# Compressed attention scores as one 30-column float32r product with split keys, issued among the query products; bias products divided over two waits

**Profiler page.** One profiled execution on the slowest core, in us unless ns is written; L12 is line 12 of the kernel. 1 busy time (PEld: TensorE's weight loads), 2 busy tenths in 40 slices (PEclk: granted clock), 3 DMA queues, 4 the chain that ended last, 5 costly groups with the idle time before them and its releaser, 6 DMA issues.

```text
span 1575.6 us, 21582 instructions
## 1 busy us (share of the span) xinstructions
PE 1534.5 (97%) x8051; PEld 1299.5 (82%) x8051; DVE 1242.1 (79%) x1127; ACT 1028.8 (65%) x971; POOL 27.9 (2%) x39
## 2 busy tenths in 40 slices
PE   7899999999999799999999999999999999999997
PEld 7889999989988688888888888888888888888885
DVE  6864545568686698898898898898898888889886
ACT  5743434356564477777777776787786777777774
POOL 1000000010000100000000000000000000000000
PEclk9999999999999899999999999999999999999999
DMA  9559855555501499999999999999999999999970
GB/s 302 204 126 210 303 183 181 180 153 194 171 28 54 149 343 381 352 353 371 352 353 377 355 344 374 366 344 364 368 342 360 374 348 352 378 348 349 378 286 27
DMA packets 209374, 448.23 MB, mean 284 GB/s; under 512 B 9307, under 2 KB 53691, under 8 KB 209324
## 3 DMA queue, kind: packets, MB, share of 16 engines
q1 hardware_dynamic: 204780, 431.41, 77.4%
q0 software_dynamic: 4112, 15.34, 4.2%
q10 hardware_dynamic: 432, 0.79, 0.2%
HBM read 442.26 MB, written 5.24 MB: 284 GB/s over the span
## 4 chain that ended last, share of the span: by engine, by line
PE 87%; DVE 6%; DMA 3%; ACT 2%; issue 1%; SPq 1%; DVEq 0%; ACTq 0%
PE ps L1579 23%; PE ps L1581 23%; PE ps L1580 23%; PE ps L1608 3%; PE ps L1610 3%; PE ps L1609 3%; DMA raw<-in_ffn_w_gu_dram 2%; PE ps L2069 2%; DVE wlo L988 1%; DMA raw<-in_rg_w_in_dram 1%; ACT whi L594 1%; PE ps L1892 1%; PE ps L1597 1%; PE ps L1953 1%; PE ps L1590 1%
## 5 line engine op out<-in xcount | busy, mean ns | idle before, releaser
L988 DVE TENSOR_TENSOR wlo<-raw,whi 128x2048 fp32r<-128x2048 f32 x409 | 931.8, 2281 | 242.1 <-ACT whi L594 239.7
L594 ACT ACTIVATE whi<-raw 128x2048 fp32r<-128x2048 f32 x409 | 780.0, 1909 | 361.2 <-PE ps L1581 258.4
L1579 PE MATMUL ps<-whi,xeh 128*128 128x512 f32 x896 | 359.1, 401 | 1.6 <-DVE xel L1451 1.6
L1581 PE MATMUL ps<-whi,xel 128*128 128x512 f32 x896 | 354.3, 395 | 0.0
L1580 PE MATMUL ps<-wlo,xeh 128*128 128x512 f32 x896 | 353.9, 395 | 0.0
L1581 PEld LDWEIGHTS ps<-whi,xel 128*128 128x128 f32 x896 | 168.5, 188 | 40.8
L1579 PEld LDWEIGHTS ps<-whi,xeh 128*128 128x128 f32 x896 | 168.4, 188 | 39.5 <-issue 1.8
L1580 PEld LDWEIGHTS ps<-wlo,xeh 128*128 128x128 f32 x896 | 168.6, 188 | 38.0
L1579 PE MATMUL ps<-whi,hth 128*128 128x512 f32 x448 | 178.5, 398 | 0.0
L1608 PE MATMUL ps<-xTh,whi 128*128 128x256 f32 x608 | 174.2, 287 | 3.8 <-DVE xTl L1047 1.5
L1581 PE MATMUL ps<-whi,htl 128*128 128x512 f32 x448 | 177.2, 395 | 0.0
(11 more groups left out here) (303 smaller groups left out, 1493.7 us busy)
## 6 DMA issues: line engine op xcount, KB each, us to landing
raw<-in_moe_w_gu_dram SPq DMA_DIRECT2D x224, 1024.0 KB, 5.3
raw<-in_moe_w_down_dram SPq DMA_DIRECT2D x112, 1024.0 KB, 5.3
raw<-in_ffn_w_gu_dram SPq DMA_DIRECT2D x24, 1024.0 KB, 6.1
raw<-in_ffn_w_down_dram SPq DMA_DIRECT2D x12, 1024.0 KB, 4.9
raw<-in_rg_w_in_dram SPq DMA_DIRECT2D x8, 1024.0 KB, 13.2
raw<-in_ple_w_gate_dram SPq DMA_DIRECT2D x8, 1024.0 KB, 5.0
raw<-in_rg_w_out_dram SPq DMA_DIRECT2D x4, 1024.0 KB, 13.1
raw<-in_nsa_w_q_dram SPq DMA_DIRECT2D x4, 1024.0 KB, 5.3
```

Of the source, the lines that this page charges most:

```text
L594: nc.scalar.activation(whi[:, n % SPL, 0:width], raw[:, n % RAW, 0:width], ACT.Copy)\
L988: v.tensor_tensor(wlo[:, n % SPL, 0:width], raw[:, n % RAW, 0:width], whi[:, n % SPL, 0:width].bitcast(F32), ALU.subtract).then_inc(lo_don ...
L1579: mm(to, sh, mh_, start=start, stop=False)
L1581: return mm(to, sl, mh_, start=False, stop=stop)
```

**Timings so far.**

| what | value |
| --- | --- |
| median of three executions | 1575.65 us |
| the profiled execution, its time | 1577.43 us |
| the profiled execution, its span | 1575.6 us |
| TensorE busy | 1534.5 us (97%) |
| VectorE busy | 1242.1 us (79%) |
| ScalarE busy | 1028.8 us (65%) |
| chain that ended last: TensorE / VectorE / DMA / ScalarE | 87% / 6% / 3% / 2% |
| the dearest group, `wlo` L988, VectorE | 409 instructions, 2281 ns each |

**Task.**

```python
n_cmp = k_cmp.shape[1]
cmp_start = jnp.arange(n_cmp, dtype=jnp.int32) * CMP_STRIDE
dist_c = pos[:, None] - (cmp_start + CMP_BLOCK - 1)[None, :]
bias_c = tbl[rel_bucket(dist_c)].transpose(2, 3, 0, 1)
s_c = jnp.einsum('bsgrd,bcgd->bgrsc', q, k_cmp) + bias_c
p_c = masked_softmax(s_c, dist_c >= 0)
o_cmp = jnp.einsum('bgrsc,bcgd->bsgrd', p_c.astype(dt), v_cmp)
```

**Change tried.**

- `kcd` becomes float32r with 30 columns for each group: 15 rounded keys, then 15 rests (one more VectorE operation). One float32r matmul of 30 columns takes the place of the float32 one of 15, and VectorE adds the two parts in `compressed_logits` (one more operation for each block).
- The scores of head pairs 0 to 3 stand after the third chunk of query products, those of pairs 4 and 5 after the fourth, those of pairs 6 and 7 after the first two `scores`. They go to banks 2 and 3 instead of 5 and 7, and the first two `transposes` wait for `sc_done`.
- In the query stage the splits (`hi_to`, `lo_to`) stop at chunk C_WO; chunk C_WO + 1 is split in halves inside the attention loop (ScalarE after heads 10 and 12, VectorE after 15 and 16), and C_WO + 2 later than before (18 and 20, 23 and 24).
- The first 8 of 23 bias products stand ahead of the recurrent block's output product, the other 15 where all stood. VectorE copies them in two parts (`take_bias`). In the recurrent block VectorE now does `y_of(0)`, `lo_to(9)`, `y_lo(0)`, then the copy, then `inputs_of(1)`.

```diff
@@ -171,7 +171,7 @@
...
         kdl = sb("kdl", [P, 2, G, S], F32R, where=at)
         vn = sb("vn", [P, 2, TB * P], where=at)
-        kcd = sb("kcd", [P, G * NC], where=at)
+        kcd = sb("kcd", [P, G, 2 * NC], F32R, where=at)
         vcb = sb("vcb", [P, G, 4 * DH], where=at)
         q0 = sb("q0", [P, KD, S], F32R, where=at)
...
@@ -835,7 +835,7 @@
...
             nc.scalar.activation(gtT[:, :], ps[0:3 * H, 3, 0:S], ACT.Tanh, scale=0.5).then_inc(gtT_done, 1)
             for m in range(KD):
-                hi_to(C_Q + m // 2 + 3)
+                hi_to(C_Q + min(m // 2 + 3, 5))
                 wait_block(act, q_ps, C_Q, m)
                 for par in range(2):
...
@@ -848,7 +848,8 @@
...
                 if m == 3:
                     act.wait_ge(w2_ps, 1)
-                    nc.scalar.activation(kcd[:, :], ps[:, 0, 0:G * NC], ACT.Copy).then_inc(kcd_done, 1)
+                    nc.scalar.activation(kcd[:, :, 0:NC], ps[:, 0, 0:G * NC].rearrange("p (g c) -> p g c", g=G),
+                                         ACT.Copy).then_inc(kcd_done, 1)
                 if m == 4:
                     warm(ACT.Exp)
...
@@ -885,8 +886,8 @@
...
                 if n in (4, 8):
                     compressed_T(n // 4 - 1)
-                if n in (10, 12):
-                    half_hi(C_WO + 2, n // 2 - 5)
+                if n in (10, 12, 18, 20):
+                    half_hi(C_WO + 1 + n // 17, 0 if n in (10, 18) else 1)
             act.wait_ge(S_ps, NA)
             for i, (t, g) in enumerate(quarters):
...
@@ -993,7 +994,7 @@
...
                     dve.wait_ge(hi_done, n + 1)
                 else:
-                    dve.wait_ge(hi_half, 1)
+                    dve.wait_ge(hi_half, n - C_WO)
                 cs = slice(CH // 2 * part, CH // 2 * (part + 1))
                 last = v.tensor_tensor(wlo[:, n % SPL, cs], raw[:, n % RAW, cs], whi[:, n % SPL, cs].bitcast(F32),
...
@@ -1148,6 +1149,22 @@
...
                 v.tensor_tensor(gg[:, hs, :], gg[:, hs, :], r_of[half], ALU.mult).then_inc(y_done, 1)
+            def take_bias(k, j0, j1):
+                dve.wait_ge(cb_ps, k)
+                for b in range(TB):
+                    first = 8 * (1 - b)
+                    c0, c1 = max(j0 - first, 0), min(j1 - first, NC)
+                    o = H * (first + c0)
+                    if c1 <= c0:
+                        continue
+                    last = v.tensor_copy(cbias[:, b, :, c0:c1],
+                                         ps[:, 3, o:o + (c1 - c0) * H].rearrange("p (c h) -> p h c", h=H))
+                    if k == 1:
+                        last.then_inc(setup_ev, 1)
+                    else:
+                        link(last)
             for m in range(8):
                 lo_to(C_IN + m // 2 + 4)
...
@@ -1156,10 +1173,11 @@
...
             inputs_of(0)
             scan_of(0)
+            y_of(0)
             lo_to(9)
-            y_of(0)
+            y_lo(0)
+            take_bias(1, 0, 8)
             inputs_of(1)
-            y_lo(0)
             scan_of(1)
             lo_to(10)
...
@@ -1220,10 +1238,7 @@
...
             for t, h in quarters:
                 xT_lo(N_KV, t, h)
-            dve.wait_ge(setup_ps, 3)
-            for b in range(TB):
-                o = 8 * H * (1 - b)
-                link(v.tensor_copy(cbias[:, b, :, :], ps[:, 3, o:o + NC * H].rearrange("p (c h) -> p h c", c=NC)))
+            take_bias(2, 8, 23)
             v.tensor_scalar(cmask[:, :, :], cbias[:, :, 0, :], NEG / 10, None, ALU.is_gt).then_inc(setup_ev, 1)
             lo_to(C_KV + 3)
...
@@ -1261,7 +1276,7 @@
...
             for m in range(KD):
-                lo_to(C_Q + m // 2 + 3)
+                lo_to(C_Q + min(m // 2 + 3, 5))
                 for par in range(2):
                     dve.wait_ge(qh_done, 2 * m + par + 1)
...
@@ -1272,6 +1287,10 @@
...
                     v.tensor_scalar(gt[:, :, :], ps[:, 3, S:S + 96].rearrange("p (t n) -> p t n", t=TB), 0.5, 0.5,
                                     ALU.mult, ALU.add).then_inc(gt_done, 1)
+                if m == 3:
+                    dve.wait_ge(kcd_done, 1)
+                    v.tensor_tensor(kcd[:, :, NC:2 * NC], ps[:, 0, 0:G * NC].rearrange("p (g c) -> p g c", g=G),
+                                    kcd[:, :, 0:NC].bitcast(F32), ALU.subtract).then_inc(kcd_done, 1)
                 if m == 4:
                     dve.wait_ge(w2_ps, 2)
...
@@ -1286,8 +1305,9 @@
...
             def compressed_logits(b):
                 dve.wait_ge(sc_ps, b + 1)
-                link(v.tensor_tensor(sc[:, b, :, :], ps[:, 5 + 2 * b, 0:H * NC].rearrange("p (h c) -> p h c", c=NC),
-                                     cbias[:, b, :, :], ALU.add))
+                by_part = ps[:, 2 + b, 0:2 * H * NC].rearrange("p (h r c) -> p r h c", r=2, c=NC)
+                link(v.tensor_tensor(sc[:, b, :, :], by_part[:, 0], cbias[:, b, :, :], ALU.add))
+                link(v.tensor_tensor(sc[:, b, :, :], by_part[:, 1], sc[:, b, :, :], ALU.add))
                 link(v.tensor_reduce(mxc[:, :], sc[:, b, :, :], AX.X, ALU.max))
                 v.tensor_tensor(sc[:, b, :, :], sc[:, b, :, :], by_head(mxc[:, :], NC), ALU.subtract)\
...
@@ -1373,8 +1393,8 @@
...
                 if k >= 0 and step in (5, 6):
                     gather_branch(k, step - 5)
-                if n in (15, 16):
-                    half_lo(C_WO + 2, n - 15)
+                if n in (15, 16, 23, 24):
+                    half_lo(C_WO + n // 8 - (n + 1) % 2, (n + 1) % 2)
             if not by_act(NA - 2):
                 copy_PT(NA - 2)
...
@@ -1714,15 +1734,26 @@
...
                 in_block(blk)
+            def compressed_bias(blocks, bank):
+                for j in blocks:
+                    at_ = 353 - CS * j
+                    last = mm(ps[:, bank, H * j:H * j + H], hotv[:, 1, at_:at_ + P], relb[:, :], start=True, stop=True)
+                last.then_inc(cb_ps, 1)
             pe.wait_ge(gelu_done, 4)
-            pe.wait_ge(yl_done, 1)
-            for n in range(2):
-                rows_product(C_OUT + n, 2 * n, low_banks, xTh, xTl, n == 0).then_inc(pe_used, 1)
-            pe.wait_ge(yl_done, 2)
-            rows_pair(C_OUT + 2, 4, low_banks, xTh, xTl, between=N_FFN0)
             pe.wait_ge(relb_in, 16)
             pe.wait_ge(relb_set, 1)
             pe.wait_ge(hot_in, 16)
+            compressed_bias(range(8), 3)
+            pe.wait_ge(yl_done, 1)
+            w = arrive(C_OUT, 2)
+            rows_part(w, 0, low_banks, xTh, xTl, 0, True)
+            pe.wait_ge(setup_ev, 1)
+            rows_part(w, 0, low_banks, xTh, xTl, 1, True).then_inc(pe_used, 1)
+            rows_product(C_OUT + 1, 2, low_banks, xTh, xTl, False).then_inc(pe_used, 1)
+            pe.wait_ge(yl_done, 2)
+            rows_pair(C_OUT + 2, 4, low_banks, xTh, xTl, between=N_FFN0)
             pe.wait_ge(x_upd, 1)
             mm(ps[0:H, 0, :], relb[:, :], hotv[:, 0, :], start=True, stop=True).then_inc(setup_ps, 1)
...
@@ -1780,17 +1811,12 @@
...
             rows_pair(C_PG0 + 2, 4, low_banks, xTh, xTl)
-            def compressed_bias(blocks):
-                for j in blocks:
-                    at_ = 353 - CS * j
-                    last = mm(ps[:, 3, H * j:H * j + H], hotv[:, 1, at_:at_ + P], relb[:, :], start=True, stop=True)
-                return last
             pe.wait_ge(psg_done, 4)
-            compressed_bias(range(23)).then_inc(setup_ps, 1)
-            for t, h in quarters:
-                norm_T(N_KV, t, h)
+            compressed_bias(range(8, 23), 3)
+            norm_T(N_KV, 0, 0)
+            norm_T(N_KV, 0, 1)
+            norm_T(N_KV, 1, 0)
+            norm_T(N_KV, 1, 1)
             def narrow_product(n, to, ready=None):
...
@@ -1819,7 +1845,7 @@
...
             pe.wait_ge(lo_done, C_KV + 2)
             transposed_product(C_KV + 1, 0, ps[:, 2, 0:S])
-            pe.wait_ge(setup_ev, 1)
+            pe.wait_ge(setup_ev, 2)
             value_rows(C_KV + 1, 3).then_inc(pe_used, 1)
             pe.wait_ge(lo_done, C_KV + 3)
...
@@ -1864,6 +1890,19 @@
...
             for t, h in quarters:
                 norm_T(N_MIX1, t, h)
+            def compressed_scores(pairs):
+                for hp in pairs:
+                    pe.wait_ge(ql_done, 2 * hp + 2)
+                    for b in range(TB):
+                        for par in range(2):
+                            h = 2 * hp + par
+                            g = h // 8
+                            last = mm(ps[:, 2 + b, 2 * NC * h:2 * NC * (h + 1)], qs[par][:, hp, P * b:P * b + P],
+                                      kcd[:, g, :], start=True, stop=True)
+                        if hp == KD - 1:
+                            last.then_inc(sc_ps, 1)
             compress(1)
             narrow_product(C_QG, ps[0:3 * H, 3, 0:S], N_MIX1).then_inc(pe_used, 1)
...
@@ -1883,20 +1922,16 @@
...
                 if n == 1:
                     compressed()
-            def compressed_scores(b):
-                if b == 0:
```

(24 more changed lines are left out.)

**Effect.** Run time went down by 0.72%.

The changed kernel takes 1564.18 us (median of 4, 1563.4 to 1566.48) against 1576.03 us for the kernel before beside it (1575.03 to 1576.75). The ratio is 0.9928, 95% interval 0.9915 to 0.9941: faster by 11.85 us, 0.7%. The two profiled spans, 1575.6 and 1561.8 us, differ by 13.8 us; single executions of one kernel mostly differ by 1 to 3 us here (once by 6.3 us, 1574.2 to 1580.5 for the kernel before in a series of 13), so the traces are used for where the time went and the medians for how much.

What follows compares the result with a forecast made beforehand. The prediction took the kernel to be bound by TensorE and the VectorE steps feeding it. Gains of 9 (scores) + 2.7 (bias) + 1.2 (wait) + 1 (clock) = 14 us led to 1562 us, range 1556 to 1569.

Steps and rivals of the forecast that it cites:

- The scores part gains 9 us: Query stage: the two old score groups, 11.5 us on the chain, less costs of new products and sums, gain 9 us.
- The split of 2.29 us leaves the stage, which pays for most of the rest: Query stage: without this split VectorE finishes the last query rests sooner, paying for most of the added score products' remaining cost.
- The score products cost 0.12 us among the query products: Query stage: 24 of 32 new matmuls at about 0.12 us each cost 2.8 us, partly covered by 1.2 us idle.
- 16 bias instructions leave the chain: 2.7 us: Old bias place: 16 of 46 instructions taking 7.86 us move into TensorE's 4.01 us wait, gaining 2.7 us.
- The wait shortens by 1.22 us; if the clock is helped too, another 1 us: TensorE's 4.01 us wait: later inputs_of(1) saves 1.22 us; small matmuls shortening the low clock after it might save another 1 us.
- Small matmuls lower the clock where full products run: Counter-case: 16- and 30-column matmuls lower the clock, costing some 16 us or more, about 1579 us; slower by over 0.2%: 0.03.

**Why the prediction was right, and where its steps missed.**

The forecast was 1562 us (1556 to 1569), 14 us faster; measured were 1564.18 us, 11.85 us faster. The mechanism was right in the main; the largest term was too high and two smaller ones too low, so that the sum came as close as it did partly by luck.

The measured outcome has three causes of 3 to 4 us each, told apart by kernels that leave one out. Each size is a difference of two medians and is known to 1 or 2 us:

- **The score products in float32r.** With the whole bias part undone, so that only the new scores and the moved splits were left, the kernel took 1571.45 us against 1575.51: 4.1 us gained. With the scores in plain float32 in the new places, it took 1568.5 us, 4.3 us more than the change. So it is the format that brings this gain: 32 products at 0.106 us instead of 64 instructions that took 11.5 us at a granted clock of 0.59. At the 0.118 us an instruction that the plain products took in the new places, at a granted clock of 0.92, 64 would take 7.6 us; by this estimate some 4 us of the 8.1 saved in these products come from the number of instructions and 4 from the clock.
- **The early bias products.** With VectorE's old order but the 8 bias products kept early it took 1568.2 us, 3.3 us less than with the bias part wholly undone.
- **The order on VectorE in the recurrent block.** That same kernel took 4.0 us more than the change. In the traces 1.6 us arise at the recurrent block's output, by a wait that is 1.02 us longer and the low clock behind it. Another 2.8 us arise some 270 us later, around the second group of bias products, where both kernels do the same work in the same order; why is open.

Point by point:

**"The scores part gains 9 us": too high, and this is the step that failed.** The prediction took the time of the old products, less that of the new ones and of the second sums, as gained. In the traces, the stretch from the start of the query stage to the first transpose of the attention output shrank from 81.1 to 75.7 us, 5.4 us; by the medians the part is worth 4.1 us. Of the trace's figure: the way from the last query rests to the second logits fell from 12.2 to 3.1 us, 9.1 us gained. Of this, 1.3 us went because the last rests come later within the query stage (20.7 us after its start before, 22.0 after), as 24 score products now stand ahead of the last query products (20.3 us with all score products behind them); 0.4 us went for the second sum; that leaves the 7.4 us between 33.3 and 25.9 us. Then 2.0 us were given back in the loop.

**"The split of 2.29 us leaves the stage, which pays for most of the rest": wrong.** The split makes the rests of a weight chunk on VectorE. The chain of waits showed it as its link, but TensorE was within 2 us of it. Its last query product ended at about 421.95 us, and the last rests on VectorE at 423.8. Once score products filled TensorE, VectorE waited for it. With the splits put back, the stretch from the query stage's start to the second logits maximum stayed at 25.9 us. And the prediction left out what the move costs where it goes: two more half splits of 1.04 us on ScalarE in a loop where its softmax steps then stood on the chain, 47.8 to 49.8 us. The whole time did not show these 2.0 us when the splits were put back (1564.08 us); that is left open.

**"The score products cost 0.12 us among the query products": right.** They took 0.106 us (16 in 1.69 us). But in float32r their place brought nothing that can be seen: with all 32 after the query products the kernel took 1565.49 us, and the stretch from the start of the query stage to the second logits maximum 25.7 us against 25.9. For plain float32 products it did count: the early places took that stretch from 33.3 to 29.7 us.

**"16 bias instructions leave the chain: 2.7 us": about right,** at 3.3 us (1571.45 against 1568.2 us). The stretch around the second group of bias products took 18.8 to 19.9 us in the three kernels with all 23 products there and 13.6 to 16.5 us in the five with 15, so one trace can't give this size.

**"The wait shortens by 1.22 us; if the clock is helped too, another 1 us": near at its own place, but too low by half for the whole.** With the early bias products kept and VectorE's old order the wait that is left is 2.08 us, the granted clock goes to 0.57 from 78 to 82 us, and some eight of the product's matmuls take 0.43 instead of 0.23 us; that costs 1.6 us there. The whole difference is 4.0 us, and the rest of it stands later, as said above. With the new order the wait is 1.06 us and the clock stayed at 1.00 in three of the four profiled kernels with that order, and fell to 0.74 and 0.83 in the fourth. The credit went to the wrong part, too: the prediction gave the clock to the small matmuls, but adding them alone to the kernel before left it at 1576.36 us against 1575.78, with the low clock as before. Whether the new order without them would hold the clock wasn't tried.

The Trainium skill, TensorE: Matmul & The Clock Gate, section "What's actually happening", says that the number of slow matmuls differs between runs of one kernel. The traces agree as far as one trace of each kernel can: in four kernels with the same work up to there, the clock from 350 to 355 us was 0.95, 0.50, 0.69 and 0.52.

**"Small matmuls lower the clock where full products run", the way to the other side.** Among the query products it did not come with float32r: the clock from 402 to 412 us was 1.00. It fell to 0.57 from 418 to 426 us, where TensorE waited 1.48 and 0.95 us for the logits; before, it had been 0.51 from 426 to 440 us. With plain float32 in the same places the clock did fall among the query products, to 0.57 from 412 to 415 us, with the query products at 0.21 us, so the danger was a real one for that format.

**What to carry to other kernels.**

Where exact float32 products are small and many, splitting one operand into a rounded part and a rest, side by side in the columns, costs one instruction where plain float32 takes two; here the format alone shortened the stretch up to the second logits by 7.6 us, the new place alone by 3.6 us, and the two together by no more than the format. A link on the chain of waits is worth only its lead over the next engine: before moving it, read when that engine ends, and what the work meets where it goes. A wait ahead of a long product costs more than its own length if the clock falls in it (1.02 us more of wait cost 1.6 us at its place), so it pays to shorten the wait itself, and small work put into it need not help. A difference of one trace is to be read place by place: here 2.8 us of one lay where both kernels do the same.

**What the runs showed of the hardware.**

- Small plain float32 products (33x16 columns) took 0.123 us an instruction at full clock (16 in 1.96 us) and 0.171 us in the later place (46 in 7.86 us), where the granted clock was 0.67. The same instructions were thus 1.4 times dearer with the lower clock.
- 32 plain float32 instructions in a row among full products, with TensorE busy all the time, were followed by 3 us at a granted clock of 0.57. Sixteen float32r products of 30 columns in the same place were not (1.00), and behind the query products the clock was 1.00 over 4 us in which 32 of them ran in a row.
- Sixteen small float32 instructions ahead of 2.08 us of idle time did not keep the clock up (0.53); the same ahead of 1.06 us did in three of four kernels.
- Parts of the program with the same work differed by up to 3.1 us in length between kernels (394.4 to 397.5 us up to the query stage), and nearly all of it arose in one stretch around the second group of bias products (13.6 to 16.5 us), with the clock low for longer or shorter. This sets the size of effect that one trace can show.
